# Second layer's first feed-forward matrix: five ungated tiles as seven block products instead of eight

### What is the reference?

```python
D_MODEL, SEQ, D_FF = 1024, 512, 2048

def conv_ffn(h, w_up, conv_w, conv_b, w_down):
    z = h @ w_up                          # (512, 1024) @ (1024, 4096)
    u = z[..., :D_FF]                     # "ungated" half
    g = dwconv3_centred(z[..., D_FF:], conv_w) + conv_b
    return (jax.nn.gelu(g, approximate=False) * u) @ w_down
```

### What does the change do?

In the second layer, groups 1 to 6 ("deep") take their weights by tile pair: two units hold the 256 columns of `u`, two those of `g`. In groups 2 to 6 ("fast") the `u` pair is computed in 2x2 blocks (row-block pair by column tile, row-block pair by token half) with seven block products instead of eight, each 128x128 by 128x256 and still three matmuls. ScalarE and VectorE prepare four mixed inputs of `x` per pair of row blocks once, ahead of group 0, and VectorE makes three sums of weight blocks per unit. The low parts of these units and sums are made by VectorE, not GpSimd. VectorE combines the products, and ScalarE takes the first tap of the deep groups.

```diff
+                    for g in DEEP:
+                        if g == FAST[0]:
+                            pe.wait_ge(f2_and_fx_dve, FX_LO + KT // 2)
+                            pe.wait_ge(ffn_dve, ffn_base(1, g - 1) + 1)
+                        elif g in FAST:
+                            pe.wait_ge(f2_and_fx_dve, FC0 + 5 * (g - FAST[0]))
+                        for h in range(2):
+                            if g in FAST:
+                                fast_products(u0 + 4 * g + h, h, 4)
+                            else:
+                                deep_products(u0 + 4 * g + h, h, 4)
+                        pe.wait_ge(ffn_dve, ffn_base(1, 0) + 8 if g < 3 else ffn_base(1, g - 2) + 2)
+                        for h in range(2):
+                            deep_products(u0 + 4 * g + 2 + h, h, 2 - 2 * (g % 2))
...
+            def fast_products(u, h, bank):
...
+                plain = ((block(0, 0), tile(0, first_half), 2, 0), (block(0, 1), tile(1, first_half), 0, 0),
+                         (block(1, 1), mixed(3), 1, 1), (block(1, 0), mixed(0), 2, 1))
+                summed = ((sums(2), tile(1, second_half), 1, 0), (sums(0), mixed(1), 0, 1), (sums(1), mixed(2), 3, 0))
...
+                    for p in (2 * h, 2 * h + 1):
+                        for a, b, at_bank, side in part:
+                            (a_hi, a_lo), (b_hi, b_lo) = a(p), b(p)
+                            out_cols = ps[:, bank + at_bank, side * HT:(side + 1) * HT]
+                            nc.tensor.matmul(out_cols, a_hi, b_hi, start=p == 0 and (at_bank, side) in opens, stop=False)
+                            nc.tensor.matmul(out_cols, a_hi, b_lo, start=False, stop=False)
+                            mm = nc.tensor.matmul(out_cols, a_lo, b_hi, start=False,
+                                                  stop=p == KT // 2 - 1 and (at_bank, side) in closes)
...
+                def fast_weights(i):
...
+                    dve.wait_ge(w_loaded[u % RING], load_value[u])
+                    if i >= 2:
+                        dve.wait_ge(w_used, u - 4 + 1)
+                    nc.vector.tensor_tensor(FWS[:, h, 1], a11, a21, ALU.subtract).then_inc(na_and_fw_sum, 1)
+                    dve.wait_ge(na_and_fw_sum, FW0 + 4 * i + 1)
+                    nc.vector.tensor_tensor(a21, a21, a22, ALU.add).then_inc(na_and_fw_sum, 1)
+                    dve.wait_ge(na_and_fw_sum, FW0 + 4 * i + 2)
+                    nc.vector.tensor_tensor(FWS[:, h, 0], a21, a11, ALU.subtract).then_inc(na_and_fw_sum, 1)
+                    dve.wait_ge(na_and_fw_sum, FW0 + 4 * i + 3)
+                    nc.vector.tensor_tensor(FWS[:, h, 2], a12, FWS[:, h, 0], ALU.subtract).then_inc(na_and_fw_sum, 1)
+
+                def fast_weights_lo(i):
...
+                    nc.vector.tensor_tensor(w_lo[:, s, :, :], w_raw[:, s, :, :], w_hi[:, s, :, :].bitcast(F32),
+                                            ALU.subtract).then_inc(b2_and_fw_lo, 1)
+                    dve.wait_ge(na_and_fw_hi, FW0 + i + 1)
+                    nc.vector.tensor_tensor(FWL[:, b], FWS[:, b], FWH[:, b].bitcast(F32),
+                                            ALU.subtract).then_inc(b2_and_fw_lo, 1)
...
+                def fast_sums(g):
...
+                    nc.vector.tensor_tensor(quarter[:, 0:2], pair(4), over(quarter[:, 3], 2), ALU.add).then_inc(f2_and_fx_dve, 1)
...
+                    nc.vector.tensor_tensor(quarter[:, 2], quarter[:, 1], ps[:, 7, 0:HT], ALU.add).then_inc(f2_and_fx_dve, 1)
...
+                    nc.vector.tensor_tensor(quarter[:, 3], quarter[:, 2], ps[:, 6, HT:T], ALU.add).then_inc(f2_and_fx_dve, 1)
+                    nc.vector.tensor_tensor(quarter[:, 1], quarter[:, 1], ps[:, 6, HT:T], ALU.add).then_inc(f2_and_fx_dve, 1)
...
+                    nc.vector.tensor_tensor(quarter[:, 1:3], quarter[:, 1:3], pair(5), ALU.add).then_inc(f2_and_fx_dve, 1)
...
+                fast_inputs()
+                fast_inputs_lo()
                 dve.wait_ge(r_done, norm_of[name] + 1)
-                for g in range(ng):
-                    group(g, 4 * (g % 2))
+                group(0, 0, 0)
+                for g in DEEP:
+                    behind, ahead = [2 * (g + i - FAST[0]) + 2 - i if g + i in FAST else None for i in (1, 2)]
+                    if behind is not None:
+                        fast_weights(behind)
+                    if g in FAST:
+                        fast_sums(g)
+                    deep_group(g, 2 - 2 * (g % 2), behind, ahead)
+                group(ng - 1, 4)
```

`fast_inputs` is 16 operations of 128x256 on VectorE, `fast_inputs_lo` four of 128x1024, each after ScalarE's high part of the same piece (`fast_inputs_hi`), which ScalarE does after `R`:

```diff
                 residual(f"wo{l}")
+                if l == 1:
+                    fast_inputs_base()
                 rms(f"up{l}")
+                if l == 1:
+                    split_to(first["up1"] + 2 + LEAD)
+                    fast_inputs_hi()
                 ffn(l)
```

More of the change, by code:

```diff
@@ L215, in program @@
         HF = at("HF", F1 + 16.5, [P, 2, T])
+        FXB = at("FXB", 16, [P, KT // 2, HT])
+        FXS, FXL = at("FXS", F1 + 37, [P, KT // 2, 4, HT]), at("FXL", F1 + 37, [P, KT // 2, 4, HT], F32R)
+        FXH = at("FXH", F1 + 21, [P, KT // 2, 4, HT], F32R)
+        FWS, FWL = at("FWS", 24, [P, 2, 3, 2, P]), at("FWL", 24, [P, 2, 3, 2, P], F32R)
+        FWH = at("FWH", 56, [P, 2, 3, 2, P], F32R)
         CS = at("CS", SCR, [P, 4, T])
@@ L329, in program, with lo_value, ffn_base @@
             count[name] = n_units - first[name]
+        DEEP = range(1, FF1 // 256 - 1)
+        FAST = DEEP[1:]
+        fast_unit = {}
+        for g in FAST:
+            for h in range(2):
+                fast_unit[first["up1"] + 4 * g + h] = 2 * (g - FAST[0]) + h
+        deep = {}
+        for g in DEEP:
+            for i, c in enumerate((256 * g, FF1 + 256 * g)):
+                for h in range(2):
+                    u = first["up1"] + 4 * g + 2 * i + h
+                    deep[u] = (4 * h, c)
+                    unit[u] = unit[u][:3] + ([(c, 256)],)
+        def lo_value(u):
+            return u + 1 - sum(f < u for f in fast_unit)
+        def ffn_base(l, g):
+            return FD * g if l == 0 else FD * FF1 // 256 + sum(8 if i in DEEP else FD for i in range(g))
         load_value, at_slot = {}, [0] * RING
@@ L370, in program, with fast_act @@
             sem(f"na_{x}") for x in ("s", "add", "mn", "exp", "rr", "p", "t", "pt", "pv")]
-        f2_hi, f2_lo = sem("f2_hi"), sem("f2_lo")
-        na_hi, na_lo = sem("na_hi"), sem("na_lo")
-        b2_sel = sem("b2_sel")
+        f2_and_fx_act, f2_and_fx_dve = sem("f2_and_fx_act"), sem("f2_and_fx_dve")
+        na_and_fw_hi, na_and_fw_sum = sem("na_and_fw_hi"), sem("na_and_fw_sum")
+        b2_and_fw_lo = sem("b2_and_fw_lo")
+        FW0, FX0, FWL0 = NA_H, NA_H, 8
+        FX_HI = FX0 + KT // 2
+        FX_LO = FX0 + 4 * (KT // 2)
+        FC0 = FX_LO + KT // 2
+        FX_ACT = FX_HI + KT // 2
+        def fast_act(g):
+            return FX_ACT + (3 * (g - FAST[0]) + 2 if g in FAST else 0)
         m_act, m_acc, m_st, m_done = [sem(f"m_{x}") for x in ("act", "acc", "st", "done")]
@@ L480, in of_head, with by_block, by_kt @@
             return slice(2 * h, 2 * h + 2)
+        def by_block(w, slot):
+            return w[:, slot, :, :].rearrange("p a (j i c) -> p a j i c", j=2, i=2)
+        def by_kt(w, slot):
+            return w[:, slot, :, :].rearrange("p a (j c) -> p (a j) c", j=2)
         def by_head(ap):
@@ L556, in _ @@
                         freed = [(w_used, u - RING + 1)] if u >= RING else []
-                        if u:
+                        if u in deep:
+                            kt, c = deep[u]
+                            sp.wait_ge(w_used, u - RING + 1)
+                            sp.dma_start(by_kt(w_raw, u % RING),
+                                         mat.rearrange("(k p) n -> p k n", p=P)[:, kt:kt + 4, c:c + 256]
+                                         ).then_inc(w_loaded[u % RING], 16)
+                        elif u:
                             load(mat, k, groups[g], u % RING, freed)
@@ L679, in _ @@
                     pool.wait_ge(lv_dve, 28 + 12)
-                lo(u)
+                if u not in fast_unit:
+                    lo(u)
             for th in range(2):
@@ L921, in ffn @@
                 for g in range(ng):
-                    split_to(u0 + 4 * g + 4 + LEAD)
+                    if l == 1 and g in FAST:
+                        act.wait_ge(w_used, u0 + 4 * g + 2)
+                        nc.scalar.activation(UU[:, 1, HT:T], ps[:, 6, 0:HT], ACT.Copy).then_inc(f2_and_fx_act, 1)
+                    split_to(u0 + 4 * g + (3 if l == 1 and g in DEEP else 4) + LEAD)
+                    if l == 1 and g in DEEP:
+                        act.wait_ge(ffn_dve, ffn_base(l, g) + 2)
+                        for q in range(2):
+                            c = PARAM_COLS["ffn_w1"][0] + 2 * g + q
+                            nc.scalar.activation(CV[:, q, :], GP[:, q, 0:T], ACT.Copy,
+                                                 scale=par[:, c:c + 1]).then_inc(f2_and_fx_act, 1)
```

(162 more changed lines are left out.)

42 lines of the change are left out of this document (25 added, 17 removed).

### Where does the old version spend its time?

The page is one execution under the profiler, slowest core; times in us unless marked ns, Lnnn a source line. Parts: engine busy times, 40 slices in busy tenths (PEclk is TensorE's granted clock), DMA queues, the critical chain, the costliest instruction groups (busy, mean ns, idle before and its releaser), DMA issues.

```text
span 2223.0 us, 25953 instructions
## 1 busy us (share of the span) xinstructions
PE 2204.4 (99%) x11052; PEld 1843.0 (83%) x11052; DVE 987.2 (44%) x1192; ACT 873.0 (39%) x1076; POOL 999.9 (45%) x431
## 2 busy tenths in 40 slices
PE   9999999999999999999999999999999999999998
PEld 7888888888888888888888888878878888888887
DVE  6252335442143405253413645277587234666603
ACT  4255434232321444332334526265564534322312
POOL 5427334444444472354443642434333453554443
PEclk9999999999999999999999999999999999999999
DMA  6315223323332341333333432343241333333322
GB/s 235 103 57 171 76 73 98 95 95 95 98 100 96 108 157 48 98 100 97 95 114 100 137 86 60 104 124 98 68 116 39 95 133 95 95 99 97 98 95 76
DMA packets 161379, 223.67 MB, mean 101 GB/s; under 512 B 24288, under 2 KB 87776, under 8 KB 161008
## 3 DMA queue, kind: packets, MB, share of 16 engines
q1 hardware_dynamic: 159424, 216.87, 31.6%
q10 hardware_dynamic: 1840, 5.15, 0.7%
HBM read 215.13 MB, written 6.85 MB: 100 GB/s over the span
## 4 chain that ended last, share of the span: by engine, by line
PE 94%; DVE 3%; ACT 1%; DMA 1%; issue 0%; POOL 0%; SPq 0%; ACTq 0%; DVEq 0%
PE ps L1259 82%; PE ps L1483 2%; PE ps L1480 1%; PE ps L1516 1%; PE ps L1495 1%; PE ps L1345 1%; PE ps L1682 1%; PE ps L1622 0%; DVE ACC L1944 0%; PE ps L1697 0%; PE ps L1709 0%; PE ps L1690 0%; PE ps L1382 0%; PE ps L1724 0%; PE ps L1815 0%
## 5 line engine op out<-in xcount | busy, mean ns | idle before, releaser
L610 POOL TENSOR_TENSOR w_lo<-w_raw,w_hi 128x1024 fp32r<-128x1024 f32 x377 | 955.2, 2543 | 1179.0 <-ACT w_hi L697 1163.4
L697 ACT ACTIVATE w_hi<-w_raw 128x1024 fp32r<-128x1024 f32 x378 | 396.1, 1056 | 873.1 <-DMA w_raw<-w_in 133.3
L1259 PE MATMUL ps<-XH,w_hi 128*128 128x512 f32 x1760 | 688.2, 391 | 0.6 <-ACT TC L1058 0.6
L1259 PE MATMUL ps<-XH,w_lo 128*128 128x512 f32 x1760 | 685.1, 389 | 0.0
L1259 PE MATMUL ps<-XL,w_hi 128*128 128x512 f32 x1760 | 684.9, 389 | 0.0
L1259 PE MATMUL ps<-HID,w_hi 128*128 128x512 f32 x1728 | 532.3, 389 | 0.1
L1259 PEld LDWEIGHTS ps<-XH,w_hi 128*128 128x128 f32 x1760 | 330.4, 188 | 70.5 <-ACT TC L1058 1.0
L1259 PEld LDWEIGHTS ps<-XL,w_hi 128*128 128x128 f32 x1760 | 330.5, 188 | 68.9 <-issue 1.0
L1259 PEld LDWEIGHTS ps<-XH,w_lo 128*128 128x128 f32 x1760 | 330.4, 188 | 68.8
L1259 PEld LDWEIGHTS ps<-HID,w_hi 128*128 128x128 f32 x1728 | 324.2, 188 | 67.6 <-DVE HID L2745 0.5
L1259 PE MATMUL ps<-HID,w_lo 128*128 128x512 f32 x864 | 336.1, 389 | 0.0
(11 more groups left out here) (426 smaller groups left out, 2303.9 us busy)
## 6 DMA issues: line engine op xcount, KB each, us to landing
w_raw<-w_in SPq DMA_DIRECT2D x72, 512.0 KB, 3.8
w_raw<-ffn_w_up SPq DMA_DIRECT2D x128, 256.0 KB, 2.8
w_raw<-w_up SPq DMA_DIRECT2D x88, 256.0 KB, 3.1
w_raw<-xa_wkv SPq DMA_DIRECT2D x32, 512.0 KB, 3.7
w_raw<-ffn_w_down SPq DMA_DIRECT2D x32, 512.0 KB, 3.8
w_raw<-w_in_c SPq DMA_DIRECT2D x24, 512.0 KB, 3.8
w_raw<-w_down SPq DMA_DIRECT2D x22, 512.0 KB, 3.6
w_raw<-xa_wq SPq DMA_DIRECT2D x16, 512.0 KB, 3.9
```

The costliest lines, as they stand in the source:

```text
L610: nc.gpsimd.tensor_tensor(w_lo[:, s, :, :], w_raw[:, s, :, :], w_hi[:, s, :, :].bitcast(F32), ALU.subtract).then_inc(lo_done, 1)
L697: nc.scalar.activation(w_hi[:, s, :, :], w_raw[:, s, :, :], ACT.Copy).then_inc(hi_done, 1)
L1259: mm = nc.tensor.matmul(ps[:, bank + m, :], a, b, start=start and j == 0 and n == 0, stop=stop and j == 1 and n == 2)
```

### How long did it take before?

| what | value |
|---|---|
| median of three runs | 2224.02 us (2223.93 to 2224.25) |
| the profiled execution's own time, and its span | 2224.81 us, 2223.0 us |
| TensorE busy over the span, granted clock | 2204.4 us (99%), 0.999 |
| VectorE, ScalarE, GpSimd busy over the span | 987.2, 873.0, 999.9 us |
| `w_hi` conversion by ScalarE, 128x1024 (mean) | 1.056 us |
| `w_lo` by GpSimd, 128x1024 (mean) | 2.543 us |
| `H` update by VectorE, 128x512 (mean) | 0.683 us |
| second layer's up stage, 963.0 to 984.7 us: TensorE / VectorE / ScalarE / GpSimd busy | 21.70 / 9.46 / 6.58 / 12.87 us |
| `R` of the second layer's feed-forward norm ready | 946.1 us |

### Faster or slower?

Run time stayed within half a per cent, up by 0.24%.

| kernel | median of its runs | beside the kernel before | ratio, 95% interval |
|---|---|---|---|
| with the change | 2229.42 us (2228.91 to 2230.37, 11 runs) | 2224.25 us (2223.93 to 2224.71, 11 runs) | 1.0024, 1.0014 to 1.0033 |

The change makes the kernel 5.2 us slower. The profiled execution took 2229.13 us, with a span of 2226.8 us; that of before took 2224.81 us, so the pair of traces shows 4.3 of the 5.2 us.

A forecast was written before the change was run, and what follows sets the result against it. TensorE was taken to bound the kernel where the change acts. From 2224.0 us, 3.9 us gained in five groups and 2 us of waiting at the start made 2222.1; predicted 2222.0 us, between 2219.8 and 2229.0.

The forecast's parts named there:

- seven products for eight: TensorE, fast groups: ungated half falls from 10.8 to 10.1 us, giving 0.75 to 0.8 us each, 3.9 us over five.
- VectorE needs about 19 us in a group of 20.9 and fits: Fast groups: about 8.8 us kept plus 3.3, 2.6 and 4.3 of new work, 19 us in 20.9, little room.
- this stage's own low part, priced at 2.2 us: Fast groups: the low part VectorE keeps, counted at 2.2 us within its kept 8.8 us per group.
- one of the new ones, priced at 1.2 us: Fast groups: VectorE gains two low parts of 1024 values at 1.2 us and two of 768 at 0.9.
- VectorE would come to group 0 near 954 us: Stage start: VectorE arrives near 954 instead of 949.0, releases ungated banks near 961 to 963; TensorE wants them at 959.9.
- The 2 us themselves: Stage start: TensorE waits 2 us, once, for group 0's ungated banks, released near 961 to 963 instead of 958.5.
- The slower outcome that was named: New low parts at 2.2 us: TensorE waits 1.5 us in five groups, 3 at start; about 2230 us; slower's chance 0.22.

### Why was the prediction wrong?

The measured main cause: at the start of the second layer's up-projection VectorE and GpSimd get in each other's way. VectorE's four new 128x1024 low parts (of the mixed inputs) ran beside four of GpSimd's (of group 1's weights), took 11.65 us instead of 4.63, and held VectorE off group 0, so that TensorE stood still for 5.8 us, until group 0's ungated banks were read, and then ran at its lower clock of 1.2 GHz for some 2.7 us. In one experiment GpSimd's four operations were cut to 32 of 512 columns; group 1's weight low parts are then left out of the result, TensorE reads the high parts in their place with as many matmuls, and VectorE's low parts begin as late as in the change. They took 4.63 us and the kernel 2220.2 us, 3.6 us under the kernel before (2223.8), where the change lies 5.2 us above it. (That cut also removes a wait of 0.95 us for a weight low part, the smaller item below.)

- That seven products for eight give about 0.78 us a group, 3.9 us in all, was right: five groups ended 20.98 us apart instead of 21.76, which is 84 x 0.120 and 48 x 0.227 us, and with the start freed of contention the kernel gained 3.6 us.
- That VectorE needs about 19 us in a group of 20.9 and fits was right: it was busy for 19.24 of 21.00 us, and TensorE did not wait in any of the five groups. The sum came out partly by luck: this stage's own low part, priced at 2.2 us, took 1.2, and one of the new ones, priced at 1.2 us, took 3.3.
- That VectorE would come to group 0 near 954 us, release its ungated banks near 961 to 963 and cost 2 us once is the step that failed. The order of the work and the place of the wait were right. The size was not: the low parts were priced at 1.2 us each, the time of an undisturbed one, and took 2.9. VectorE came at 960.65 and released the banks at 966.55; TensorE waited 5.8 us.
- The 2 us themselves rested on the same oversight from the other side. Their 961 to 963 us took over group 0's length on VectorE from the kernel before, 949.0 to 958.5 (9.5 us), which already held GpSimd's contention: its taps took 7.1 us there. In the changed kernel GpSimd was done when the taps began, they took 3.6 us, and the same stretch took 5.9 us. With GpSimd's work cut away VectorE did come at 953.4, near the forecast 954, released the banks at 959.3, and TensorE hardly waited.
- The forecast left out what the wait brings with it, 1.5 us by the slow clock. It also left out 0.95 us at the start of group 1, because the change has ScalarE convert one weight unit fewer ahead of the norm's factor `R`. Converting that unit early again brought the kernel to 2225.2 us, 1.4 us above the kernel before. That gives back more than the 0.95 us, because one of GpSimd's four operations then runs ahead of VectorE's low parts, which took 8.2 us instead of 11.65.
- The slower outcome that was named, the new low parts at 2.2 us each, took that figure off the right row but saw it as a property of this stage's operations, and put it into the five groups. It was the time of a neighbour: in all 16 cases the timeline shows a GpSimd operation beside it. In the five groups one of VectorE's four low parts did take 3.3 us beside GpSimd, in four of the five, and the order had room for it; at the start there was none. The time named, 2230 us, was nearly the measured one by another road, and that is luck.
- Making the inputs' high parts earlier, ahead of `R`, does not save the change: the kernel took 2225.1 us. VectorE's low parts then took 4.63 us, but `R` and the weight conversions behind it came 2 us later, and TensorE waited 3.2 us for the first weight low part of group 1 and fell to the lower clock. GpSimd's four operations then lay beside group 0's taps (11.4 us instead of 3.6), which nobody waited for there. Both mends together gave 2224.9 us: the taps took 9.7 us, and TensorE waited 2.9 us for the ungated banks. What is shown is that the contention costs the time in the change; an order of the three engines that avoids every such wait while all the work is done was not found.

The Trainium skill ("SBUF — State Buffer", section "SBUF: two separate sides") says that VectorE and GpSimd share a pair of ports by an exclusive lock, and that a VectorE operation with two SBUF inputs and a GpSimd operation that reads SBUF shut each other out for their whole length. The traces come near it: alone, the two sets need 4.63 us and 4 x 2.39 = 9.6 us, 14.2 us in a row, and together they took from 947.22 to 960.7, 13.5 us, so all but 0.7 us of the sum. Read ahead of the forecast, that sum, an estimate, would have put VectorE at group 0 by 961.4, where it came at 960.65.

### What carries over to other kernels?

Before work is put on VectorE ahead of a deadline, look at what GpSimd does in the same microseconds, and price overlapping operations with two SBUF inputs nearly in a row, not side by side (here 13.5 us for 4.63 and 9.6). A row whose mean is twice that of the same shape elsewhere can be a sign of such an overlap (2.2 us for 1.22 here): look for the neighbour in the timeline before the figure is used, and also before a stretch of the kernel before is taken over into a forecast. For a change that gains evenly over a stage, the one-time work at its start has to be laid out microsecond by microsecond, engine by engine, for a wait there can undo it all.

### What did the runs show of the hardware that was not expected?

- A wait of TensorE near 3 us brings the lower clock in some executions and not in others. With the one weight unit converted early again the profiled execution had a wait of 3.3 us, kept the full clock and took 2223.67 us, the lowest of ten; their median was 2225.19. Waits of 3.2 and 2.9 us in the profiled executions of the two kernels with earlier high parts were followed by windows at 0.82 and 0.85. The kernels with such waits spread over 2.5 to 2.9 us, the one without a wait over 0.9. The mean granted clock on record for each execution goes with it in part: 0.997 in the slowest of each of the three kernels (2226.3 to 2226.5 us), 0.999 in the fastest of the two with earlier high parts (2223.6 and 2223.8), but 0.998 in the fastest of the third. That the clock makes this spread is argued, not shown for each execution.
- Some of VectorE's operations with one tensor in SBUF are held up by GpSimd too, and not all. Group 0's two first taps (`TENSOR_SCALAR` of 128x512), 0.9 us undisturbed, took 4.4 to 5.0 us beside it, in the kernel before too. The products with `R` that take their other input from PSUM were not: `GP` of group 0 in the kernel before (949.01 us, GpSimd busy from 947.12 to 954.4) and of the first fast group in the changed one (1000.15 us, GpSimd busy from 997.87 to 1001.0) took 1.23 us each, as long as undisturbed.
